# State-space layer: exponentials ahead of the last gate slab, group factors by power on GpSimd, and one output slab split later

**Profile.** One profiled execution on the slowest core, in us unless ns is written; L12 is line 12 of the kernel. 1 busy time (PEld: TensorE's weight loads), 2 busy tenths in 40 slices (PEclk: granted clock), 3 DMA queues, 4 the chain that ended last, 5 costly groups with the idle time before them and its releaser, 6 DMA issues.

```text
span 1794.6 us, 31291 instructions
## 1 busy us (share of the span) xinstructions
PE 1745.8 (97%) x12508; PEld 1617.4 (90%) x12508; DVE 1369.8 (76%) x2130; ACT 995.1 (55%) x1582; POOL 16.0 (1%) x22
## 2 busy tenths in 40 slices
PE   8899999989999999999998999999999999899999
PEld 7699999989999988999997698889988998588899
DVE  4758887877888788889975778888888865856653
ACT  6555545766554555446576646553655455755542
POOL 0200000000000000000000000000000000000000
PEclk9899999999999999999999999999999999999999
DMA  9325568434547677785542056779577844035552
GB/s 360 115 111 181 179 229 309 168 138 161 184 176 277 251 288 280 295 313 181 175 185 95 1 188 227 276 278 367 214 280 280 315 164 141 24 120 192 185 186 92
DMA packets 62296, 367.12 MB, mean 205 GB/s; under 512 B 7056, under 2 KB 7184, under 8 KB 27504
## 3 DMA queue, kind: packets, MB, share of 16 engines
q1 hardware_dynamic: 61632, 362.69, 54.9%
q0 software_dynamic: 560, 3.01, 0.4%
HBM read 364.63 MB, written 1.05 MB: 204 GB/s over the span
## 4 chain that ended last, share of the span: by engine, by line
PE 85%; DVE 7%; ACT 6%; issue 1%; DMA 0%; SPq 0%; DVEq 0%; ACTq 0%
PE psum L487 17%; PE psum L363 16%; PE psum L365 16%; PE psum L364 16%; PE psum L489 8%; PE psum L414 2%; DVE lo L1690 2%; ACT hi L1102 2%; PE psum L477 1%; ACT S L1145 1%; PE psum L509 1%; PE psum L808 1%; ACT XGS L1136 1%; PE psum L885 1%; PE psum L480 1%
## 5 line engine op out<-in xcount | busy, mean ns | idle before, releaser
L1690 DVE TENSOR_TENSOR lo<-raw,hi 128x1024 fp32r<-128x1024 f32 x522 | 619.0, 1224 | 202.0 <-ACT hi L1102 201.8
L1102 ACT ACTIVATE hi<-raw 128x1024 fp32r<-128x1024 f32 x522 | 522.7, 1051 | 383.4 <-PE psum L365 369.0
L487 PE MATMUL psum<-XHL,hi 128*128 128x512 f32 x1280 | 452.5, 399 | 0.0
L363 PE MATMUL psum<-HH,hi 128*128 (+1 forms) x1328 | 380.0, 286 | 2.2 <-DVE HL L2108 0.9
L364 PE MATMUL psum<-HL,hi 128*128 (+1 forms) x1328 | 377.6, 284 | 0.0
L365 PE MATMUL psum<-HH,lo 128*128 (+1 forms) x1328 | 377.6, 284 | 0.0
L363 PE MATMUL psum<-XHL,hi 128*128 128x256 f32 x1304 | 370.8, 284 | 2.2 <-DVE lo L1690 2.2
L364 PE MATMUL psum<-XHL,hi 128*128 128x256 f32 x1304 | 369.0, 283 | 0.0
L365 PE MATMUL psum<-XHL,lo 128*128 128x256 f32 x1304 | 368.9, 283 | 0.0
L489 PE MATMUL psum<-XHL,lo 128*128 128x256 f32 x1280 | 359.5, 281 | 0.0
L487 PEld LDWEIGHTS psum<-XHL,hi 128*128 128x128 f32 x1280 | 240.5, 188 | 60.0
(11 more groups left out here) (320 smaller groups left out, 1788.8 us busy)
## 6 DMA issues: line engine op xcount, KB each, us to landing
raw<-slabs_dram SPq DMA_DIRECT2D x270, 1024.0 KB, 4.8
modw<-wmod_dram SPq DMA_DIRECT2D x144, 512.0 KB, 5.7
A<-small_dram POOLq DMA_DIRECT2D x1, 1536.0 KB, 13.1
X<-x_dram SPq DMA_DIRECT2D x4, 256.0 KB, 5.0
raw<-slabs_dram SPq DMA_DIRECT2D x2, 512.0 KB, 7.6
out_dram<-X SPq DMA_DIRECT2D x4, 256.0 KB, 2.3
cond<-cvec_dram POOLq DMA_DIRECT2D x1, 512.0 KB, 7.9
A<-tab_dram POOLq DMA_DIRECT2D x1, 512.0 KB, 15.6
```

The costliest lines, as they stand in the source:

```text
L363: mm(dst, wh, xh, start=start, stop=False, skip_group_check=True)
L487: mm(dst, hi[:, k, j * P:(j + 1) * P], XHL[:, kt, :, :].rearrange("p a t -> p (a t)"), start=start, stop=False, skip_group_check=True)
L1102: f(hi[:, k % SPLIT, at], raw[:, n % RAW, at], ACT.Copy).then_inc(q["hi_ready"], 1)
L1690: v.tensor_tensor(lo[:, k % SPLIT, at], raw[:, n % RAW, at], hi[:, k % SPLIT, at].bitcast(F32), ALU.subtract).then_inc(q["lo_ready"], 1)
```

**Old kernel.**

| | before |
|---|---|
| median of 3 runs | 1796.86 us (1796.28 to 1797.13) |
| profiled execution, its own time | 1796.46 us |
| span of the profile | 1794.6 us |
| TensorE (PE) busy | 1745.8 us, 97% |
| VectorE (DVE) busy | 1369.8 us, 76% |
| ScalarE (ACT) busy | 995.1 us, 55% |
| GpSimd (POOL) busy | 16.0 us, 1%, 22 instructions |
| chain that ended last | PE 85%, DVE 7%, ACT 6%, issue 1% |

**Reference program.**

```python
def ssd_mixer(h, w_in, conv_w, conv_b, dt_bias, a_log, d_skip, norm_g, w_out):
    proj = h @ w_in
    z, xbc, dt_raw = jnp.split(proj, [D_INNER, D_INNER + SSD_CONV_CH], axis=-1)
    xbc = jax.nn.silu(depthwise_conv_centred(xbc, conv_w, conv_b))
    xs, Bm, Cm = ...
    dt = jax.nn.softplus(...)
    A = -jnp.exp(a_log).reshape(2, g, r)
    y_fwd = ssd_chunked(xs, dt[:, :, 0], A[0], Bm, Cm)      # decay = exp(masked sums)
    y_bwd = flip(ssd_chunked(flip(xs), flip(dt[:, :, 1]), A[1], flip(Bm), flip(Cm)))
    y = y_fwd + y_bwd + xs * d_skip.reshape(g, r)[..., None]
    y = y.reshape(b, s, D_INNER) * jax.nn.silu(z)
    y = rms_norm_2(y.reshape(b, s, g, SSD_NORM_GROUP), norm_g.reshape(g, SSD_NORM_GROUP))
    return y.reshape(b, s, D_INNER) @ w_out
```

**Patch.** The exponentials of heads 0 and 1 are made before the last gate slab is read. That slab's gate is z/2 * (1 + tanh(z/2)): tanh and half of z by ScalarE, the product by VectorE at head 4. The split of output slab 1 moves from heads 3 and 4 to behind the loop. The factors of the groups are (mean + eps) ** -0.5 on GpSimd; the square roots on ScalarE and the reciprocals on VectorE are taken out. The diagonals of groups 0 and 1 come at head 30, spread 0 before the last pair's output, and the last gates after the first scaling. The spreads between the output slabs are placed anew: 2 before slab 1, 3 and 4 before slab 2, 5 and 6 before slab 3, 7 before slab 4.

```diff
--- before.py
+++ after.py
@@ -247,6 +247,7 @@
               for k, at in enumerate((hh_at, hl_at, hh_at, hl_at))]
         QH = over("QH", [P, MLA_H, T], F32, hh_at)
         KH = over("KH", [P, MLA_H, T], F32, hl_at)
+        LAST_TANH, HALVES = S[:, 3584:4096], tiny[:, 240:252]
         MT = [S[:, at:at + 512] for at in (1024, 1536, 2560, 3072)]
         SW = A2[:, 0:12, :].rearrange("p a (b c) -> p (a b) c", c=P)
         INV = A2[:, 12:16, :]
@@ -879,6 +880,8 @@
                     pe.wait_ge(q["yz_ready"], pair - 1)
                 if pair % 2 and pair >= 3:
                     group_sums((pair - 3) // 2)
+                if pair == 15:
+                    spread(0)
                 pe.wait_ge(q["mt_ready"], 2 * pair + 2)
                 for j in range(2):
                     for row in (0, 64):
@@ -887,7 +890,6 @@
                                   skip_group_check=True)
                 last.then_inc(q["y_ready"], 1)
 
-            spread(0)
             spread(1)
 
             def ssd_rest(s):
@@ -895,11 +897,15 @@
                     pe.wait_ge(q["yz_ready"], 16)
                     group_sums(SSD_G - 1)
                     spread(2)
+                if s == 2:
                     pe.wait_ge(q["ysum_kept"], 2)
                     spread(3)
-                if s in (2, 3):
-                    spread(2 * s)
-                    spread(2 * s + 1)
+                    spread(4)
+                if s == 3:
+                    spread(5)
+                    spread(6)
+                if s == 4:
+                    spread(7)
 
             pe.wait_ge(q["decay_made"], SSD_H)
             down_stage("ssd_out", ssd_rest)
@@ -1486,10 +1492,26 @@
                 f(XST[:, r // 2 * 4:r // 2 * 4 + 4, r % 2, :], bank[4 + r % 4].rearrange("p (a t) -> p a t", a=4),
                   ACT.Copy).then_inc(q["xs_turned"], 1)
 
+            def exps(h):
+                act.wait_ge(q["expo_ready"], h + 1)
+                if h >= 4:
+
+                    act.wait_ge(q["mt_ready"], h - 3)
+                b, E = 4 + 2 * (h % 2), EX[h % 4]
+                f(E[:, 0:2, :].rearrange("p a t -> p (a t)"), bank[b][:, 0:T], ACT.Exp, bias=cols[:, 0, h:h + 1])
+                f(E[:, 3, :], bank[b][:, T + P:2 * T], ACT.Exp, bias=cols[:, 1, h:h + 1])
+                f(E[:, 4, :], bank[b + 1][:, 0:P], ACT.Exp, bias=cols[:, 0, 32 + h:33 + h])
+                f(E[:, 2:6:3, :], bank[b + 1][:, T:2 * T].rearrange("p (a t) -> p a t", a=2), ACT.Exp,
+                  bias=cols[:, 1, 32 + h:33 + h]).then_inc(q["decay_made"], 1)
+
             for s in range(25):
                 n = N0["ssd_in"] + s
                 if s < 24:
                     split_hi(n + 2)
+                else:
+                    act.wait_ge(q["cols_ready"], 1)
+                    exps(0)
+                    exps(1)
                 act.wait_ge(q["slab_used"], n + 1)
                 b = bank[n % 4]
                 if s == 0:
@@ -1507,6 +1529,10 @@
                     last.then_inc(q["lin_ready"], 1)
                     if c:
                         ssd_silu(c - 1)
+                elif s == 24:
+                    f(LAST_TANH, b[:, :], ACT.Tanh, scale=0.5)
+                    f(A1[:, 14:16, :], b.rearrange("p (a t) -> p a t", a=2), ACT.Copy,
+                      scale=0.5).then_inc(q["gate_kept"], 1)
                 elif SSD_KINDS[s] == "Z":
                     z = SSD_Z.index(s)
                     f(A1[:, 2 * z:2 * z + 2, :], b.rearrange("p (a t) -> p a t", a=2),
@@ -1531,42 +1557,25 @@
                     keep_turned(r + 1)
                 if s == 23:
                     ssd_silu(15)
-            f(tiny[:, 61:62], tiny[:, 60:61], ACT.Exp)
-            act.wait_ge(q["cols_ready"], 1)
 
             def group_squares(g):
                 act.wait_ge(q["yz_ready"], 2 * g + 2)
                 f(S[:, g % 2 * 512:(g % 2 + 1) * 512].rearrange("p (a t) -> p a t", a=2),
                   A1[:, 2 * g:2 * g + 2, :], ACT.Square).then_inc(q["ysq_ready"], 1)
 
-            for h in range(SSD_H):
-                act.wait_ge(q["expo_ready"], h + 1)
-                if h >= 4:
-
-                    act.wait_ge(q["mt_ready"], h - 3)
-                b, E = 4 + 2 * (h % 2), EX[h % 4]
-                f(E[:, 0:2, :].rearrange("p a t -> p (a t)"), bank[b][:, 0:T], ACT.Exp, bias=cols[:, 0, h:h + 1])
-                f(E[:, 3, :], bank[b][:, T + P:2 * T], ACT.Exp, bias=cols[:, 1, h:h + 1])
-                f(E[:, 4, :], bank[b + 1][:, 0:P], ACT.Exp, bias=cols[:, 0, 32 + h:33 + h])
-                f(E[:, 2:6:3, :], bank[b + 1][:, T:2 * T].rearrange("p (a t) -> p a t", a=2), ACT.Exp,
-                  bias=cols[:, 1, 32 + h:33 + h]).then_inc(q["decay_made"], 1)
-                if h == 3:
-                    split_hi(N0["ssd_out"] + 1)
+            for h in range(2, SSD_H):
+                exps(h)
                 if h % 4 == 2 and h >= 6:
                     group_squares((h - 6) // 4)
-            f(tiny[:, 61:62], tiny[:, 60:61], ACT.Sqrt)
-            act.wait_ge(q["ysum_kept"], 1)
-            f(tiny[:, 80:92], tiny[:, 64:76], ACT.Sqrt, scale=1.0 / 256, bias=tiny[:, 59:60]).then_inc(q["yroot_ready"], 1)
+            split_hi(N0["ssd_out"] + 1)
 
             def round_y(g):
                 act.wait_ge(q["yn_ready"], g + 1)
                 f(HH[:, 2 * g:2 * g + 2, :], A1[:, 2 * g:2 * g + 2, :], ACT.Copy).then_inc(q["yh_ready"], 1)
 
-            group_squares(SSD_G - 1)
             round_y(0)
             round_y(1)
-            act.wait_ge(q["ysum_kept"], 2)
-            f(tiny[:, 92:96], tiny[:, 76:80], ACT.Sqrt, scale=1.0 / 256, bias=tiny[:, 59:60]).then_inc(q["yroot_ready"], 1)
+            group_squares(SSD_G - 1)
             for g in range(2, 6):
                 round_y(g)
                 if g % 2:
@@ -2224,6 +2233,24 @@
                               in1=bank[2 + pair % 2][:, 0:T], op0=ALU.mult, op1=ALU.add))
                 v.tensor_tensor(A1[:, pair, :], A1[:, pair, :], t, ALU.mult).then_inc(q["yz_ready"], 1)
 
+            def diagonal(g):
+                for j in range(2):
+                    last = v.tensor_scalar(A2[:, g, j * P:(j + 1) * P], ident,
+                                           tiny[:, 96 + 2 * g + j:97 + 2 * g + j], None, ALU.mult)
+                last.then_inc(q["ydiag_ready"], 1)
+
+            def scale_group(g):
+                dve.wait_ge(q["yspread_ready"], g + 1)
+                for k in (2 * g, 2 * g + 1):
+                    last = stt(out=A1[:, k, :], in0=A1[:, k, :], scalar=col("snorm", k), in1=bank[g % 4][:, 0:T],
+                               op0=ALU.mult, op1=ALU.mult)
+                last.then_inc(q["yn_ready"], 1)
+
+            def group_rest(g):
+                dve.wait_ge(q["yh_ready"], g + 1)
+                v.tensor_tensor(HL[:, 2 * g:2 * g + 2, :], A1[:, 2 * g:2 * g + 2, :],
+                                HH[:, 2 * g:2 * g + 2, :].bitcast(F32), ALU.subtract).then_inc(q["h_ready"], 1)
+
             dve.wait_ge(q["cols_ready"], 1)
             for h in range(SSD_H):
                 E, g = EX[h % 4], h // 4
@@ -2237,47 +2264,32 @@
                 v.tensor_tensor(MT[h % 4].rearrange("p (j t) -> p j t", j=2),
                                 E[:, 0:4, :].rearrange("p (j a) t -> p j (a t)", j=2),
                                 two(bank[g % 2][:, :]), ALU.mult).then_inc(q["mt_ready"], 1)
-                if h % 2 and h >= 3:
+                if h % 2 and 3 <= h < 31:
                     gate_y(h // 2 - 1)
                 if h == 4:
-                    split_lo(N0["ssd_out"] + 1)
-
-            def diagonal(g):
-                for j in range(2):
-                    last = v.tensor_scalar(A2[:, g, j * P:(j + 1) * P], ident,
-                                           tiny[:, 96 + 2 * g + j:97 + 2 * g + j], None, ALU.mult)
-                last.then_inc(q["ydiag_ready"], 1)
-
-            def scale_group(g):
-                dve.wait_ge(q["yspread_ready"], g + 1)
-                for k in (2 * g, 2 * g + 1):
-                    last = stt(out=A1[:, k, :], in0=A1[:, k, :], scalar=col("snorm", k), in1=bank[g % 4][:, 0:T],
-                               op0=ALU.mult, op1=ALU.mult)
-                last.then_inc(q["yn_ready"], 1)
-
-            def group_rest(g):
-                dve.wait_ge(q["yh_ready"], g + 1)
-                v.tensor_tensor(HL[:, 2 * g:2 * g + 2, :], A1[:, 2 * g:2 * g + 2, :],
-                                HH[:, 2 * g:2 * g + 2, :].bitcast(F32), ALU.subtract).then_inc(q["h_ready"], 1)
-
-            dve.wait_ge(q["yroot_ready"], 1)
-            step.link(v.reciprocal(tiny[:, 96:108], tiny[:, 80:92]))
-            diagonal(0)
-            diagonal(1)
+                    dve.wait_ge(*ssd_count(24))
+                    step.link(stt(out=A1[:, 14:16, :], in0=two(LAST_TANH), scalar=1.0, in1=A1[:, 14:16, :],
+                                  op0=ALU.add, op1=ALU.mult))
+                if h == 30:
+                    dve.wait_ge(q["yroot_ready"], 1)
```

(55 more changed lines are left out.)

**Estimate beforehand.** TensorE was taken as the head loop's limit once running, waiting on ScalarE and VectorE at its start and in the tail. Terms -5 -3 -1 +9.6, plus 0.6 us for slow matmuls, came to 1798.0 us, range 1791.0 to 1804.0 us.

**After the run.** Run time stayed within half a per cent, up by 0.35%.

The kernel takes 1803.15 us (median of 10 runs, 1800.17 to 1806.14); before, timed beside it, 1796.84 us. The ratio is 1.0035 with a 95% interval of 1.0027 to 1.0043: slower by some 6 us. The profiled execution took 1804.95 us, which is 1.8 us above the median of the ten; its span is 1803.1 us, 8.5 us above that of before.

A forecast was written before the change was run, and what follows sets the result against it.

The forecast's parts named there:

- gains of 9 us: Head loop start and tail: 5 us off at the start, 3 us for an earlier output stage, 1 us of slow matmuls.
- 10.2 us given back: Output stage: 9.6 us of TensorE stalls before slabs 2, 3 and 4, plus 0.6 us for slower matmuls after them.
- the case that the spreads hold no split up: Output slabs 2 to 4: the moved spreads do not delay the splits, and the time is near 1788 us.
- Gain at the start of the head loop: Head loop start: exponentials' wait of 2.6 us goes, two slab splits leave, a gate product enters; 5 us off.
- Earlier output stage: Tail: factors from GpSimd, earlier first scaling and no table load let the output stage begin about 3 us earlier.
- The waits for the splits of slabs 2 to 4: Output slabs 2, 3 and 4: TensorE stands about 3.2 us three times behind group scaling, 9.6 us given back.
- The clock: Output stage: about 1 us of slow matmuls may go at its start; 0.6 us added for slow ones after stalls.
- The strongest way to slower: Output slabs 2 to 4: each stall drops the clock, about 1.5 us each; start gives only 4 us; 1803 us.

**Why the time lay in the predicted range, and which term was wrong.**

The forecast was 1798.0 us (1791.0 to 1804.0 us), about no change, from gains of 9 us against 10.2 us given back. Measured were 1803.15 us, 6.3 us more than before. The waits were forecast rightly; the price of the lower clock behind them was not.

The main cause of the measured outcome: the change moved the spreads of groups 3, 5 and 7 (TensorE's two short matmuls each that bring a group's factor to all partitions) from one slab ahead to directly before output slabs 2, 3 and 4. In ScalarE's and VectorE's program order the splits of those slabs stand behind the scaling of these groups, so TensorE waits 3.5, 3.5 and 3.9 us, and each time it then runs at half its clock for a while. In the traces that costs 10.1 us of waits and 5.0 us of clock, 15.1 us in all, against 7.9 us gained ahead of the output stage. With only the places of the spreads put back, the rest of the change takes 1787.13 us where the kernel before takes 1795.67 us, close to the 1788 us that the forecast gave for the case that the spreads hold no split up; with only the places of the spreads changed, the old kernel takes 1811.22 us.

Point by point:

- Gain at the start of the head loop, forecast 5 us: measured 6.06 us. The forecast listed the right parts, 2.6 us of waiting for the first exponentials and 2.9 us of splits on the chain, less 0.7 us for the new gate product (measured 0.68 us). It left out the clock: the 2.6 us of waiting had put the first pair's matmuls at half clock, and without it they take 1.4 us less (2.54 against 3.93 us). With the split of output slab 1 put back into the head loop the gain was 2.0 us in the trace, so the moved split was worth 4.05 us there, more than its pieces on the chain (1.65 and 1.22 us); some 0.85 us of it was again the lower clock behind a wait.
- Earlier output stage, forecast 3 us: measured 1.9 us (2.90 us at its start, less 1.03 us at the last pair). The forecast gave the power on GpSimd no time; it takes 2.56 us for 12 columns, and the trace shows VectorE standing 1.00 us for it and TensorE 0.91 us behind VectorE; no run took the power out. The two gains together came to 7.9 us, where 8 had been forecast: that is luck, as 1.1 us too little at the start made up for 1.1 us too much here.
- The waits for the splits of slabs 2 to 4, forecast as three times 3.2 us or 9.6 us: the trace shows 10.9 us, and TensorE idle for 10.1 us more than before. The chain read from the old trace (scale, round, first half of the split, 3.6 us) was the right one.
- The clock, the step that failed: the forecast took 1 us off for fewer slow matmuls as the output stage begins, and put 0.6 us on for slow ones after the waits. The output stage has 5.0 us more busy time for the same matmuls. Its first slab still runs slow for a time (6.9 us to the group sums, 7.3 us before), so 0.4 us came of the 1 us, and each wait cost some 1.7 us on average (5.0 / 3) after it ended. With idle matmuls filling the waits the stage shrinks by 5.2 us and the kernel takes 1797.40 us, which shows that the idle time, through the clock, made those matmuls slow. The old trace had the price already: matmuls of 0.21 instead of 0.12 us for some 3 us in the first output slab, behind the idle time ahead of it, at a granted clock of 0.50 there. The strongest way to slower that the forecast named, three drops of the clock of 1.5 us each, is what happened. That its 1803 us came so near is in part luck: it put the gain at the start at 4 us where 6.06 us were measured, and still took off 3 and 1 us in the tail where 1.9 and 0.4 us came. The Trainium skill, "TensorE: Matmul & The Clock Gate", Part 1, has this rule: the array runs at 1.2 GHz after idleness and at 2.4 GHz when kept busy. The traces agree: 0.50 behind each of the three waits (behind the first only after about 1 us), 1.00 later in the same slab, and 0.98 over the whole stage with the waits filled.

The rest of the difference between the two traces: the square root's table load, taken out of the tail, is now made as the next norm begins, and takes 1.28 us on ScalarE there, of which some 0.28 us shows (from the end of the last split on ScalarE to the first square, 1.53 us against 1.25 us).

**What to carry to other kernels.**

On engines that run in program order, ask of every producer that is moved what else stands behind its consumer in that engine's queue: a spread of 0.5 us, moved one slab later, held up the weight split of that slab until TensorE stood 3.5 us for it. Putting the spread back cured it; the other way, the split ahead of the group's scaling in those queues, was not tried. Price a new wait of TensorE of some 3 us with the clock that follows it, from the rows of the same trace: here half as much again. When a change joins several edits, read each stage from a common mark; this one hid a gain of 8 us behind one misplaced part. And a forecast that prices the idle time that a change adds or takes away should price the clock behind it each time: it was 5.0 us added here and 1.4 us taken away.

**What the runs showed of the hardware that was not expected.**

GpSimd's power is slow and grows with the columns: 2.55 us for 128 x 12 and 1.01 us for 128 x 4, about 0.19 us per column (an estimate: 1.54 us over 8 columns), while the multiply-add on the same 12 columns takes 0.20 us. What it replaced took, in the trace of before, 1.28 us for the table load, 0.29 us for the square root and 0.22 us for the reciprocal.

A change of ScalarE's function table costs 1.28 us here and nothing more: the load starts at 954.41 us and the first exponential at 955.70 us. The Trainium skill, "ScalarE: Activation LUTs", section "What ACT_TABLE_LOAD costs", gives the same 1283 ns for the load, and some 1380 ns more for draining the engine, which no trace here shows. The same page's list of sets has tanh in one set with exp; the trace agrees, as between the exponentials and the tanh at 958.47 us there is no load.
